# A two-layer decoder trunk: three more projections with 512-column products

### Which function is being tuned?

```python
for i in range(DEPTH):                       # 2 layers
    mod = (cs @ ada_w[i] + ada_b[i])[:, None, :]
    sh1, sc1, g1, sh2, sc2, g2 = jnp.split(mod, 6, axis=-1)
    h = rms_norm(x, norm1_g[i]) * (1.0 + sc1) + sh1
    mix = dilated_attention(h, ...) if i == 0 else s5_mixer(h, ...)
    # dilated_attention ends in  o.reshape(B, T, V_COLS) @ w_out
    x = x + g1 * mix
    h = rms_norm(x, norm2_g[i]) * (1.0 + sc2) + sh2
    x = x + g2 * conv_ffn(h, ...)            # ends in  (silu(gate) * up) @ w_down
return rms_norm(x, final_norm_g)
```

### What was edited?

Three names go into `WIDE`:

```diff
-WIDE = {"qkv1", "qkv", "ssm_out", "up1a", "up1a_end", "down1a", "up1b", "up1b_end",
+WIDE = {"attn_out", "down0a", "down0b", "qkv1", "qkv", "ssm_out", "up1a", "up1a_end", "down1a", "up1b", "up1b_end",
         "down1b"}
```

### What does the profiler show before the change?

How to read it: one execution, slowest core, us unless ns; L and a number is a source line. 1 busy time by engine, 2 the same in 40 slices (tenths; PEclk the granted TensorE clock), 3 DMA queues, 4 the chain that set the end, 5 groups by cost and what they waited for, 6 DMA issues and landing times.

```text
span 2823.5 us, 54753 instructions
## 1 busy us (share of the span) xinstructions
PE 2739.8 (97%) x21036; PEld 2496.3 (88%) x21036; DVE 2255.8 (80%) x3003; ACT 1267.8 (45%) x1775; POOL 468.3 (17%) x461
## 2 busy tenths in 40 slices
PE   8799999999999999999999999989999999999998
PEld 3797888888899999999999999989878888888887
DVE  7887877777879988989989788977898875666655
ACT  1334444444434544434444344444365553455542
POOL 4061011011033111000111111224401110000121
PEclk9899999999999999999999999999999999999999
DMA  9979887787766888878988877768867766555563
GB/s 363 358 269 362 314 280 266 263 271 270 259 212 225 299 298 290 290 234 300 320 303 306 276 229 227 234 220 298 291 223 241 272 177 186 193 187 185 180 184 111
DMA packets 241699, 724.60 MB, mean 257 GB/s; under 512 B 50912, under 2 KB 59872, under 8 KB 240736
## 3 DMA queue, kind: packets, MB, share of 16 engines
q1 hardware_dynamic: 185184, 666.98, 69.3%
q10 hardware_dynamic: 56320, 54.93, 6.2%
HBM read 700.58 MB, written 25.43 MB: 257 GB/s over the span
## 4 chain that ended last, share of the span: by engine, by line
PE 84%; DVE 8%; issue 4%; DMA 2%; POOL 1%; ACT 1%; ACTq 0%; SPq 0%; DVEq 0%; POOLq 0%
PE proj L1832 31%; PE proj L1835 15%; PE proj L1837 11%; PE proj L1839 10%; PE proj L1838 10%; DVE acc L1030 3%; DVE w_lo L1121 1%; DMA ada<-in_ada_w 1%; PE proj L1831 1%; DMA raw<-in_w_in 1%; PE ps L1922 1%; PE ps L1951 1%; PE proj L1922 1%; PE ps L2035 1%; DVE work L1083 1%
## 5 line engine op out<-in xcount | busy, mean ns | idle before, releaser
L571 ACT ACTIVATE w_hi<-raw 128x1024 fp32r<-128x1024 f32 (+1 forms) x896 | 936.1, 1045 | 1382.7 <-PE proj L1839 574.1
L1121 DVE TENSOR_TENSOR w_lo<-raw,w_hi 128x1024 fp32r<-128x1024 f32 (+1 forms) x896 | 1114.1, 1244 | 450.4 <-ACT w_hi L571 445.3
L1832 PE MATMUL proj<-h_hl,w_hi 128*128 128x512 f32 x3232 | 1140.6, 401 | 7.1 <-DVE work L1299 4.3
L1835 PE MATMUL proj<-h_hl,w_lo 128*128 128x256 f32 x3030 | 853.4, 282 | 0.0
L1832 PEld LDWEIGHTS proj<-h_hl,w_hi 128*128 128x128 f32 x3232 | 599.9, 189 | 138.5 <-DVE work L1299 4.6
L1835 PEld LDWEIGHTS proj<-h_hl,w_lo 128*128 128x128 f32 x3030 | 575.7, 190 | 7.2
L1837 PE MATMUL proj<-h_hl,w_hi 128*128 128x256 f32 x1888 | 550.4, 292 | 24.3 <-DVE h_hl L1076 11.0
L1838 PE MATMUL proj<-h_hl,w_hi 128*128 128x256 f32 x1888 | 540.4, 286 | 0.0
L1839 PE MATMUL proj<-h_hl,w_lo 128*128 128x256 f32 x1888 | 540.1, 286 | 0.0
L1837 PEld LDWEIGHTS proj<-h_hl,w_hi 128*128 128x128 f32 x1888 | 367.5, 195 | 34.0 <-issue 12.3
L1030 DVE SCALAR_TENSOR_TENSOR acc<-ada,cs,acc 128x1024 f32<-128x1024 f32 x285 | 391.8, 1375 | 0.9 <-DMA ada<-in_ada_w 0.8
(11 more groups left out here) (259 smaller groups left out, 2388.2 us busy)
## 6 DMA issues: line engine op xcount, KB each, us to landing
raw<-in_w_up SPq DMA_DIRECT2D x352, 512.0 KB, 5.1
ada<-in_ada_w SPq DMA_DIRECT2D x348, 512.0 KB, 5.5
raw<-in_w_in SPq DMA_DIRECT2D x224, 512.0 KB, 5.9
raw<-in_w_down SPq DMA_DIRECT2D x128, 448.0 KB, 3.7
raw<-in_w_down SPq DMA_DIRECT2D x64, 512.0 KB, 3.8
raw<-in_w_out SPq DMA_DIRECT2D x32, 512.0 KB, 4.7
raw<-in_ssm_w_in SPq DMA_DIRECT2D x32, 512.0 KB, 4.7
raw<-in_ssm_w_gate SPq DMA_DIRECT2D x32, 512.0 KB, 5.9
```

The source lines that it names most:

```text
L571: nc.scalar.activation(w_hi[:, j % LAG, 0:nk * P], raw[:, j % s.ring, 0:nk * P], ACT.Copy).then_inc(hi_ready, 1)
L1121: V.tensor_tensor(w_lo[:, j % LAG, 0:nk * P], raw[:, j % s.ring, 0:nk * P], w_hi[:, j % LAG, 0:nk * P].bitcast(F32), ALU.subtract).then_in ...
L1832: ins = mm(both, w_hi[:, j % LAG, w], hl[:, k].rearrange("p c t -> p (c t)"), start=(k == 0), stop=end)
L1835: ins = mm(o, w_lo[:, j % LAG, w], hi[:, k, :], start=False, stop=False)
```

### How long did it take before?

| | before |
|---|---|
| time, median of 3 runs | 2828.19 us (2826.05 to 2828.47) |
| profiled execution, its own time | 2825.26 us |
| its span in the profile | 2823.5 us |
| TensorE busy | 2739.8 us (97%) |
| TensorE weight loads (PEld) | 2496.3 us (88%) |
| VectorE busy | 2255.8 us (80%) |
| ScalarE busy | 1267.8 us (45%) |
| GpSimd busy | 468.3 us (17%) |
| mean granted TensorE clock | 0.987 |

### What was expected?

It took TensorE, busy 97% of the span, as the limit, with VectorE setting the pace in the wide attention output. Sum: 2828.2 + 6 - 5.6 + 0.5, about 2829 us, range 2822 to 2836.

### What happened to the run time?

New time over old: 1.0015, so close to no change.

The changed kernel takes 2829.97 us (median of 20 runs, 2827.88 to 2835.89); the kernel before takes 2826.19 us beside it (20 runs). The ratio is 1.0015 with a 95% interval of 1.0008 to 1.0022: some 4 us slower.

A forecast was written before the change was run, and what follows sets the result against it.

The forecast's parts named there:

- Its gain: In the two first-layer down-projections, the wide form was to save 2.8 us each, 5.6 us together.
- its loss: In the attention output, VectorE sets the pace and the stage ends about 6 us later; the norm behind it waits.
- the price: The second layer's already wide down-projection, 352 tiles in 125.10 us against 127.90, was taken to price each down-projection's gain: 2.8 us.
- half microsecond for the extra update of the last block: Behind down0b, the last block's second x update stands ahead of the norm and adds 0.5 us.
- one more update of `x` per block: In the attention output, 0.51 us more per block takes VectorE's cycle from 5.56 to 6.1 us, its work to 100.2 us.
- 2 of its 4.6 us of idle time: In the attention output, perhaps two of VectorE's 4.6 us idle can be filled; the waits on the last heads stay.
- The rival that the forecast named: In the attention output, VectorE's extra work fits into waits and TensorE's buffer; time falls to about 2821 us; faster 0.10.
- worry that VectorE might starve TensorE in the first down-projection: In down0a, VectorE would reach 93% and starving could add some us; slower 0.17.

### Why was the prediction right, and where its terms were off?

The forecast was 2829 us, about 1 us above the kernel before and no change worth the name; the time is 2829.97 us against 2826.19 us, a ratio of 1.0015. The mechanism held: the two first-layer down-projections gain, the attention output loses more than both gain, and the loss comes from VectorE. That the time came within 1 us is in part luck. The forecast added 0.9 us to 2828.2 us, the median of three runs, and the median of 20 is 2 us lower; the measured change is 3.8 us. Its gain was too large and its loss too small, both to the same side.

**The down-projections gain little, because the columns, which stay the same, set the pace and not the number of weight loads.** The forecast took the second layer's down-projection, already wide, as the price: 125.1 us against 127.9, so 2.8 us each. The trace of the changed kernel has 125.4 and 125.1 us. The forecast's half microsecond for the extra update of the last block came too: from the start of the second one's last product to the square of the last block of `x`, for which the norm waits, it is 1.5 us where it was 0.8. With the two down-projections changed alone the kernel is 0.11% faster (0.9989, 0.9980 to 0.9998). For 352 tiles 2.5 to 2.8 us are 7 to 8 ns a tile: the same 768 columns in two products in place of three. The Trainium skill ("TensorE: Matmul & The Clock Gate", section "Wait — 56ns, not 53.3ns?") gives a full-clock product its columns over 2.4 GHz plus a fixed 2.5 ns or so; one product less for each of 352 tiles would by that page be worth an estimated 0.9 us a stage. The direction agrees, the measured saving is about three times as large, and the measurement decides.

**The attention output loses, because VectorE sets its pace: this is the main cause of the outcome.** The forecast was that one more update of `x` per block, 0.51 us, would turn VectorE's cycle from 5.56 to 6.1 us and lengthen the stage by 6 us. It became 6.07 us and 7.3 us: from the first product to the square of the last block of `x` 96.9 us became 104.2. With the attention output changed alone the kernel is 0.24% slower (1.0013 to 1.0034). With the second update left out there, and all else as in the change, the stage is back at 96.5 us, the cycle at 5.56 us and the kernel at 2824.73 us, 0.11% below the kernel before. Moving the update earlier, so that the PSUM bank comes free sooner, took away TensorE's waits for the bank and left the time where it was (a ratio of 1.0016); the cycle was still 5.94 us and the stage 102.4 us. So it is in the main VectorE's total work that counts, not the moment of the release.

**What was mis-sized.** The forecast let VectorE fill 2 of its 4.6 us of idle time in that stage. It filled almost none: 7.7 us of extra updates (16 of 0.48 us, with their waits 8.2) lengthened the stage by 7.3. Of VectorE's idle time 3.4 us lay in the stage's first 24.8 us, mostly in waits for the last attention heads and for the first blocks, and a cycle that is already full later cannot use it. That idle time was not filled but grew, to 4.4 us; first before, then after:

```profile
core 0: us, PE busy (x) PEld busy (x) DVE busy (x) ACT busy (x) POOL busy (x), PEclk, DMA share, GB/s
800.20:825.00 24.80, 22.78 (x184) 21.94 (x182) 21.37 (x27) 10.39 (x15) 9.22 (x9) 1.00 0.51 161
```

```profile
798.20:823.00 24.80, 22.49 (x118) 18.53 (x116) 20.44 (x26) 9.40 (x14) 9.28 (x9) 0.93 0.46 145
```

In the middle of the stage there was nothing left to fill before the change:

```profile
825.00:895.00 70.00, 70.00 (x585) 69.98 (x584) 69.09 (x76) 26.15 (x25) 31.01 (x25) 1.00 0.82 267
```

TensorE and VectorE both busy for 70 us is a stage with two limits, and the wide form moved work from the one to the other.

**What the forecast did not have.** Two small returns, about 1.2 us each. The first is behind the first down-projection: TensorE comes to the next up-projection (`up0b`) sooner, but VectorE is 99% busy in the first part of it, so from one down-projection's last product to the next one's first the time grows from 258.8 to 259.9 us; it does so in every run in which the first down-projection is wide and in none in which it isn't. TensorE's waits for VectorE's `work` (line 1487) there grow from 0.8 to 1.7 us.

The second is behind the attention output. From the square of the last block of `x` to the first product of the next projection it is 7.0 us where it was 5.7. TensorE's few products for the norm lie in this stretch, and after a longer wait for VectorE's last blocks they run at the lower of its two clock levels, 1.2 GHz and not 2.4. These are its weight loads for the mean of the squares and its products that spread the result (`rstd`), in the changed kernel:

```profile
903.11 0.50 PEld L1885 LDWEIGHTS pout<-mean_w,sumsq 128*128 128x128 f32 x2 [3.22 <-POOL sumsq L1623]
903.49 0.55 PEld L1887 LDWEIGHTS pout<-mean_w,last_square 128*128 128x128 f32 x2
...
906.25 1.22 PE L1895 MATMUL pout<-ident,rstd 128*128 128x128 f32 x4 [1.27 <-DVE rstd L1067]
```

and the same before:

```profile
897.64 0.30 PEld L1885 LDWEIGHTS pout<-mean_w,sumsq 128*128 128x128 f32 x2 [1.30 <-POOL sumsq L1623]
897.86 0.30 PEld L1887 LDWEIGHTS pout<-mean_w,last_square 128*128 128x128 f32 x2
...
900.19 0.71 PE L1895 MATMUL pout<-ident,rstd 128*128 128x128 f32 x4 [1.49 <-DVE rstd L1067]
```

A single load takes 333 ns where it took 192, and the granted clock in the 22 us from that square is 0.77 where it was 0.84; it is 0.84 too in both runs without the loss in the attention output. With the attention output changed alone TensorE waited as long, but the loads were still at the upper level and only the spreading at the lower:

```profile
905.86 0.30 PEld L1885 LDWEIGHTS pout<-mean_w,sumsq 128*128 128x128 f32 x2 [3.23 <-POOL sumsq L1623]
...
908.19 1.22 PE L1895 MATMUL pout<-ident,rstd 128*128 128x128 f32 x4 [1.27 <-DVE rstd L1067]
```

There the stretch takes 6.2 us, 0.5 more than before and not 1.3. So the lower level accounts for most of this return by the trace; no run changed the clock by itself.

The sum by the trace is 7.3 + 1.2 - 1.3 - 1.8 + 0.1 = +5.5 us, by the runs +4 us (0.08% to 0.22%); the forecast of +1 had the signs and the stages right, the loss in the attention output 1.3 us too small, and the two returns at nothing. The rival that the forecast named, that the extra work would vanish in waits and buffers and the time would fall to 2821 us, is not what happened: in the attention output almost nothing of the extra work was absorbed. In the down-projections it was, but for the last block. The forecast's worry that VectorE might starve TensorE in the first down-projection did not come true either: VectorE was busy 113.34 of 125.40 us there, 90%, and TensorE all of them.

### What carries over to other kernels?

Before moving work from the busiest engine to another, look at the cycle of one block in that stage, not at the share of the span: VectorE was busy 80% of the span here, but 69.09 of 70 us in the one stage that lost. A setting that is shared by several stages should be priced and chosen for each of them: here with the two down-projections alone wide the kernel is 0.11% faster than before, with the attention output alone 0.24% slower. And a saving in front of a stage that another engine nearly fills is partly given back in it. In the attention output the table operations are 2.90 us of VectorE's 6.07 us a block; moving them to a stage where VectorE has room was not tried.

### What did the runs show of the hardware that I had not expected?

Three products of 256 columns cost 363 ns a tile, stage overheads included (127.90 us over 352 tiles), and 512 plus 256 columns 355 ns (125.10 us over 352), so taking a third of the weight loads away saved 2%: the loads ran beside the products and were not the limit.

A VectorE operation of a quarter of the size costs more than a quarter of the time: the fold of 128x256 takes 0.48 us, and 0.51 from its start to that of the update that waits for it, against 1.22 us for the 128x1024 low half. The Trainium skill ("VectorE: DVE Perf Modes", section "The TRN2 errata — SBUF-src ops pay a fixed extra latency per instruction") gives a float32 `tensor_tensor` (N + 151)/0.96 ns, 691 ns for N = 512 and by the formula an estimated 1224 ns for 1024. The trace has 0.69 and 1.22 us for operations of these sizes, so that rule holds here. It is a rule for `tensor_tensor`; the fold is a `scalar_tensor_tensor` that reads PSUM, and its 0.48 us stands on the trace alone.
